# Queries of a chunked retention projected two chunks ahead, transposed beside the scores of the chunk in front

## Chip, cores and metric

One Trainium2 chip, all 8 NeuronCores, one launch. The time is the device time of the slowest core in microseconds.

## What is computed

A layer of a diffusion backbone over 4 samples of 4096 tokens with 1024 channels. Tokens are normalised and modulated, go through one wide input projection, and feed two branches: a gated depthwise convolution, and a bidirectional multi-scale retention with 8 heads. Both are projected, gated, added and projected out. The retention, per chunk of 128 tokens and head, for one direction:

```
scores = einsum('bhnid,bhnjd->bhnij', qc, kc) * dmask
inner  = einsum('bhnij,bhnjv->bhniv', scores, vc)
cross  = einsum('bhnid,hi,bhndv->bhniv', qc, q_dec, s_prev)   # state before the chunk
ret    = inner + cross                                        # both directions are added
ret_n  = (ret - mean) * rsqrt(var + EPS) * gn_w               # per head
y_b    = (silu(zb) * ret_n) @ w_b
```

q and k are rotated (2D rotary) before that.

## The kernel before

Each core takes half of one sample's sequence, 2048 tokens as 16 chunks, mirrored on every second core. The program has stages: the other half's chunks and the context are folded into a state (to about 165 us); the own chunks' keys, values and backward states are made from the last chunk to the first (`w1`, `w2`); then comes the **retention loop** (L1054 to L1086), from 252 to 473 us, in which the change lies; then the convolution branch, and the mixing and output projection.

The order of the work is written out by hand. A small recorder (`Prog`) puts every operation on the queue of its engine in program order, and derives semaphore waits from named buffers, whose names stand for byte ranges of SBUF; an engine runs its queue in order, so a waiting instruction holds up all behind it. PE's operations are groups of matmuls, DVE's and POOL's are small groups.

One turn n of the loop issues, in this order:

- `rope_load(n + 2)`, a 64 KB DMA on SP into one of three tables.
- `r_Fst(n)` (ACT, L892) stores the forward state F for chunk n; `r_Fmul(n + 1)` (POOL, L884) decays F.
- `r_sc(n)`: the scores, 8 small matmuls (L912), from kT and the transposed queries `qdT[n % 2]`; then the mask on DVE (L920) into `PT`.
- `r_q(n + 1)`: the query projection (`proj`, 8 matmuls, L560), the rotation on DVE (`rope`, L547 to L554) into `q_rb`, and two multiplications by the decays on POOL (L863, L864) into `qfb`.
- `r_norm(n - 1)`: 8 ACT instructions (L967) write the normalised rows `retn` from the two PSUM banks of chunk n - 1.
- `filler(n, 0)`, then `r_ret(n)`: 16 matmuls (L933, L934), with bn_stats and bn_aggr on DVE (L941, L948), two small steps (L951, L953) and two on POOL (L955, L957).
- for n < 3 two groups `g_zb` with `r_rtp(n - 1)` between them; later fillers, with `r_rtp` after filler 1. `r_rtp` transposes `retn` into v: on PE by way of bank P0 and an ACT copy (L981, L984) for n < 3, by a DMA transpose on SP (L974) from 3 on.
- for n = 4, 8, 12 `b1` (DVE, L1004) multiplies the transposed rows of four chunks by the SiLU gate; `wb` fillers need it.
- `r_Fadd(n + 1)` (DVE, L888).
- fillers 2 and 3, then `r_qtp(n + 1)`: the transposition of `qfb` into `qdT`: on PE by way of P0 and an ACT copy (L877, L880) for chunks 0 to 3, by a DMA transpose on SP (L870) from 4 on. Fillers 4 and 5.

Fillers are groups of eight 512-column matmuls (`mm8`, L989) for the gates `zb` and `gb` and for `wb`. They exist from chunk 4 on (and 16 to 19 are run behind the loop). An ACT instruction evacuates zb (SiLU, L996) and gb (tanh, L1013), a DVE instruction wb (L1019). Their banks come from `next_bank()`, which deals out 5, 6, 7, 0 in turn; `r_q` takes bank 5 for n < 4 and `next_bank()` later. For n < 4 scores and results rotate through the pairs (1, 2), (3, 4), (6, 7); the zb groups of turn n take the pair that the scores of turn n + 1 will write. From 4 on scores use (1, 2) and results (3, 4).

`q_rb` and `qfb` have two copies, but only chunk 0 uses copy 1: `i = 1 if n == 0 else 0`, since `retn` lies in the bytes of `qfb[1]`. The convolution stage starts with `hcg(0, 0)` (two `mm8` into P6 and P7, an ACT copy L1107 and a DVE product L1108), `r_norm(15)` and `filler(16, 0)`.

Of the kernel before, what the change touches and what calls it, by code (L numbers as in the profile page):

```python
# [7 lines left out]
BF16 = mybir.dt.bfloat16  # L8
# [6 lines left out]
NCH = 16  # L15
# [84 lines left out]
def build_program():  # L100
# [28 lines left out]
    with es:  # L129
# [4 lines left out]
        def pf(i):  # L134
            return PS[i][:, :]

        def pb(i):
            return PS[i][:, :].bitcast(BF16)

        def at(off, shape, dt):  # L140
            esz = 2 if dt == BF16 else 4
            n = int(np.prod(shape[1:]))
            lo, hi, mem = next(r for r in REG if r[0] <= off < r[1])
            assert off % 4 == 0 and off + n * esz <= hi, (off, shape)
            ap = mem[:, (off - lo) // 2:(off - lo + n * esz) // 2]
            if dt != BF16:
                ap = ap.bitcast(dt)
            if len(shape) == 3:
                ap = ap.rearrange("p (a b) -> p a b", a=shape[1])
            elif len(shape) == 4:  # L150
                ap = ap.rearrange("p (a b c) -> p a b c", a=shape[1], b=shape[2])
            return ap

        def own(name, off, nbytes, halves="lh"):
            P.alias[name] = tuple((g, h) for g in range(off // GRAN, (off + nbytes - 1) // GRAN + 1) for h in halves)

        def buf(name, off, shape, dt, halves="lh"):
            own(name, off, int(np.prod(shape[1:])) * (2 if dt == BF16 else 4), halves)
            return at(off, shape, dt)
# [3 lines left out]
        TMP = ROPE + 3 * 512  # L163
# [10 lines left out]
        EX = WGB + 16384  # L174
# [54 lines left out]
        PT = buf("PT", EX + 2048, [128, 2, 4, 128], BF16)  # L229
        q_rb = [buf(f"q_rb{i}", TMP + 10240 + i * 1024, [128, 8, 64], BF16) for i in range(2)]  # L230
        qfb = [buf(f"qfb{i}", TMP + 12288 + i * 2048, [128, 8, 128], BF16) for i in range(2)]
        retn = buf("retn", TMP + 14336, [128, 1024], BF16)

        xm = [at(XMT + b * 8192, [128, 8, 512], BF16) for b in range(4)]
        for b in range(4):
# [90 lines left out]
        def wload(name, ap, src):  # L326
            P.dma("pool", lambda e: e.dma_start(out=ap, in_=src.rearrange("p (k c) -> p k c", k=8)), name, writes=[name])
# [182 lines left out]
        for p in range(8):  # L510
            blk, j = (p // 2) % 2, 2 * (p % 2)
            n = 16 + 2 * p
# [249 lines left out]
        def put_stb(n):  # L762
            P.op("pool", lambda e: e.tensor_copy(out=st[64:128, n, :], in_=RF[64:128].rearrange("p a b -> p (a b)")),
                 reads=["R"], writes=[f"stb{n}"], half="h")
# [19 lines left out]
        def w2(ch):  # L784
            n = ch["n"]
            j = n % 2

            def f_ktp(e):
                ins = None
                kr = k_rb[j].rearrange("p h f -> p (h f)")  # L790
                for hp in range(4):
                    ins = e.transpose(out=pb(7)[:, hp * 128:(hp + 1) * 128], in_=kr[:, hp * 128:(hp + 1) * 128], identity=identb)
                return ins
            P.op("pe", f_ktp, reads=[f"k_rb{j}", "identb"], writes=["P7"])
            P.op("act", lambda e: e.activation(out=kT[:, n], in_=pb(7)[:, 0:512].rearrange("p (a b) -> p a b", a=4), func=AF.Copy),
                 reads=["P7"], writes=[f"kT{n}"])

            def f_kv(e):
                ins = None
                for h in range(8):  # L800
                    ins = e.matmul(pf(5 + h // 4)[:, (h % 4) * 128:(h % 4 + 1) * 128], lhsT=kfb[j][:, h, :],  # L801
                                   rhs=vb[:, n, h * 128:(h + 1) * 128], start=True, stop=True)
                return ins
            P.op("pe", f_kv, reads=[f"kfb{j}", f"v{n}"], writes=["P5", "P6"])
            if n < 15:
                def f_stf(e):
                    e.activation(out=st[0:64, n + 1, 0:512], in_=pf(5)[0:64, :], func=AF.Copy)
                    return e.activation(out=st[0:64, n + 1, 512:1024], in_=pf(6)[0:64, :], func=AF.Copy)  # L808
                P.op("act", f_stf, reads=["P5", "P6"], writes=[f"stf{n + 1}"])
            if n > 0:  # L810
                def f_state(e):
                    ins = None
                    for h in range(8):
                        pk_ = pf(5 + h // 4)[:, (h % 4) * 128:(h % 4 + 1) * 128]
                        ins = e.scalar_tensor_tensor(out=RF[64:128, h, :], in0=RF[64:128, h, :], scalar=dch[64:128, 8 + h:9 + h],  # L815
                                                     in1=pk_[64:128, :], op0=ALU.mult, op1=ALU.add)
                    return ins
                P.op("dve", f_state, reads=["P5", "P6", "R", "dec"], writes=["R"])
                put_stb(n - 1)
# [23 lines left out]
        def rope_load(n):  # L843
            P.dma("sp", lambda e: e.dma_start(out=ropet[n % 3], in_=rope_d[n, :, :]), f"ropet{n % 3}", writes=[f"ropet{n % 3}"])
# [3 lines left out]
        def next_bank():  # L848
            b = (5, 6, 7, 0)[bank_i[0] % 4]
            bank_i[0] += 1  # L850
            return b

        def XB(tb):
            return [f"xm{tb}_{j}" for j in range(4)]

        def r_q(n, b):
            ch = {"xm": (n // 4, n % 4)}
            i = 1 if n == 0 else 0
            proj(b, ch, wq, "wq")
            rope(b, n % 3, qc, qs, "qcs", q_rb[i], f"q_rb{i}")  # L860

            def f_qfb(e):
                e.tensor_tensor(out=qfb[i][:, :, 0:64], in0=q_rb[i], in1=qdec[:, 0:8].unsqueeze(2).broadcast_to([128, 8, 64]), op=ALU.mult)  # L863
                return e.tensor_tensor(out=qfb[i][:, :, 64:128], in0=q_rb[i], in1=qdec[:, 8:16].unsqueeze(2).broadcast_to([128, 8, 64]), op=ALU.mult)  # L864
            P.op("pool", f_qfb, reads=[f"q_rb{i}", "qdec"], writes=[f"qfb{i}"])

        def r_qtp(n):
            i = 1 if n == 0 else 0
            if n >= 4:
                P.dma("sp", lambda e: e.dma_start_transpose(out=qdT[n % 2], in_=qfb[i].rearrange("p a b -> p (a b)")),  # L870
                      f"tq{n % 2}", reads=[f"qfb{i}"], writes=[f"qdT{n % 2}"])
                return

            def f_qdtp(e):
                ins = None
                for h in range(8):
                    ins = e.transpose(out=pb(0)[:, h * 128:(h + 1) * 128], in_=qfb[i][:, h, :], identity=identb)  # L877
                return ins
            P.op("pe", f_qdtp, reads=[f"qfb{i}", "identb"], writes=["P0"])
            P.op("act", lambda e: e.activation(out=qdT[n % 2], in_=pb(0).rearrange("p (a b) -> p a b", a=8), func=AF.Copy),  # L880
                 reads=["P0"], writes=[f"qdT{n % 2}"])
# [110 lines left out]
        def g_zb(tb, c, b=None):  # L992
            b = next_bank() if b is None else b
            P.op("pe", lambda e: mm8(e, b, lambda k: wzb[:, k, c * 128:(c + 1) * 128], lambda k: xm[tb][:, k, :]),
                 reads=["wzb"] + XB(tb), writes=[f"P{b}"])
            P.op("act", lambda e: e.activation(out=sz[:, c, :], in_=pf(b), func=AF.Silu), reads=[f"P{b}"], writes=[f"sz{c}"])  # L996
# [45 lines left out]
                return  # L1042
            {"zb": g_zb, "gb": g_gb, "wb": g_wb}[g[0]](g[1], g[2])

        rope_load(0)
        rope_load(1)
        r_q(0, 1)
        w2(prev)
        g_zb(0, 0, 2)
        g_zb(0, 1, 3)  # L1050
        wload("wgb", wgb, wgb_d)
        wload("wb", wb, wb_d)
        r_qtp(0)
        for n in range(NCH):  # L1054
            if n + 2 < NCH:
                rope_load(n + 2)
            r_Fst(n)
            if n + 1 < NCH:
                r_Fmul(n + 1)
            r_sc(n)  # L1060
            if n + 1 < NCH:
                r_q(n + 1, 5 if n < 4 else next_bank())
            if n > 0:
                r_norm(n - 1)
            filler(n, 0)
            r_ret(n)
            if n < 3:
                free = PAIRS[(2 * n + 2) % 3]
                g_zb(0, 2 + 2 * n, free[0])
            filler(n, 1)  # L1070
            if n > 0:
                r_rtp(n - 1)
            if n < 3:
                g_zb(0, 3 + 2 * n, free[1])
            if n > 0 and n % 4 == 0:
                b1(n // 4 - 1)
            if n + 1 < NCH:
                r_Fadd(n + 1)
            filler(n, 2)
            filler(n, 3)  # L1080
            if n + 1 < NCH:
                r_qtp(n + 1)
            filler(n, 4)
            filler(n, 5)
            if n >= 12:
                slab_load(n - 12, wA_d[0, n - 12])  # L1086
# [352 lines left out]
```

How the kernel before makes its waits and increments, by code:

```python
        def replay(name, eng):  # L1330
            for waits, fn, inc in P.streams[name]:
                for skey, val in waits:
                    eng.wait_ge(sems[skey], val)
                if fn is None:
                    continue
                ins = fn(eng)
                ins.then_inc(sems[inc[0]], inc[1])
```

## Time and profile before

| | |
|---|---|
| median of 3 runs | 910.59 us (909.9 to 910.84) |
| profiled execution | 909.72 us |
| its span, slowest core (7) | 908.2 us |
| spans of the cores | 898.9 to 908.2 us |
| granted clock of TensorE, mean by core | 0.985 to 0.992 |
| busy on core 7 | PE 815.4 (90%), DVE 447.4, ACT 366.9, POOL 318.5 us |
| chain that ended last | PE 76%, DVE 7%, ACT 7%, DMA 5%, issue 3% |

The span is that of the slowest core from its first to its last instruction; 1.5 us of the execution lie around it. The chain is followed back from the last instruction to what released it at each step.

### The profile page before, as it was taken

The numbers are of one execution on the slowest core, as the hardware profiler recorded it, in microseconds if no ns is written. First come the engines' busy times: TensorE is split into PE (matmuls) and PEld (weight loads), VectorE is DVE, ScalarE is ACT, GpSimd is POOL, SyncE is SP. The second block draws the span as 40 slices with busy tenths as digits, with TensorE's granted clock in tenths as the row PEclk, the third lists the DMA queues.
The fourth block names the chain that finished last, engine by engine and source line by source line (L and its number), as shares of the span: only waits on it lengthen the run. The fifth ranks groups of instructions, "written<-read, shape, count | busy, mean of one in ns | idle before, by whom it ended". The sixth has DMA issues, their size and how long they took to land.

```text
span 908.2 us, 14424 instructions; the slowest of 8 cores (898.9 to 908.2 us)
## 1 busy us (share of the span) xinstructions
PE 815.4 (90%) x4656; PEld 394.1 (43%) x4656; DVE 447.4 (49%) x1057; ACT 366.9 (40%) x653; POOL 318.5 (35%) x337
## 2 busy tenths in 40 slices
PE   0179999989975999998989999999999999999995
PEld 0145455545543444344444444444444444444442
DVE  3467515656766755666624424442364511343435
ACT  3499556677556434434323212222122211122122
POOL 0046325454567354444510123202242233233341
PEclk9999999989999899999999999999999999999998
DMA  8987603930074134132451362244006070034233
GB/s 245 292 258 189 158 12 100 179 113 7 10 115 96 32 48 48 33 51 52 71 91 25 64 123 41 53 93 93 1 1 139 27 160 0 23 107 150 72 115 139
DMA packets 49824, 82.33 MB, mean 91 GB/s; under 512 B 29259, under 2 KB 35531, under 8 KB 48086
## 3 DMA queue, kind: packets, MB, share of 16 engines
q1 hardware_dynamic: 44422, 54.14, 21.5%
q0 software_dynamic: 5328, 27.27, 17.0%
q8 instruction: 38, 0.62, 0.3%
q14 instruction: 36, 0.29, 0.1%
HBM read 93.72 MB, written 8.39 MB: 112 GB/s over the span
## 4 chain that ended last, share of the span: by engine, by line
PE 76%; DVE 7%; ACT 7%; DMA 5%; issue 3%; POOL 1%; SPq 1%; DVEq 0%; ACTq 0%; POOLq 0%
PE P L989 51%; PE P L560 12%; PE P L1253 6%; DMA wt<-ada_w 4%; ACT tm L967 2%; DVE vb L1004 2%; PE P L676 2%; PE P L456 1%; DVE tm L815 1%; DVE cm L941 1%; ACT st L892 1%; PE P L620 1%; PE P L933 1%; PE P L934 1%; PE P L801 1%
## 5 line engine op out<-in xcount | busy, mean ns | idle before, releaser
L989 PE MATMUL P<-xmt,vb 128*128 128x512 bf16 x1280 | 283.1, 379 | 2.7 <-DVE wt L1152 1.8
L989 PEld LDWEIGHTS P<-xmt,vb 128*128 128x128 bf16 x1280 | 124.5, 98 | 152.5 <-issue 3.6
L560 PE MATMUL P<-wt,xmt 128*128 128x512 bf16 x688 | 163.0, 389 | 5.7 <-ACT xmt L482 3.4
L989 PE MATMUL P<-xmt,wt 128*128 128x512 bf16 x512 | 118.3, 383 | 1.5 <-ACT tm L967 1.5
L560 PEld LDWEIGHTS P<-wt,xmt 128*128 128x128 bf16 x688 | 65.8, 100 | 84.3 <-issue 15.0
L1155 POOL TENSOR_TENSOR kz<-tm,wt 128x1024 bf16<-128x1024 f32 x16 | 45.7, 2857 | 161.3 <-DVE wt L1152 161.3
L989 PEld LDWEIGHTS P<-xmt,wt 128*128 128x128 bf16 x512 | 49.7, 99 | 59.3 <-issue 4.4
L1232 DVE SCALAR_TENSOR_TENSOR tm<-tm,P 128x512 f32<-128x512 f32 x32 | 22.0, 688 | 87.5 <-PE P L989 87.5
L989 PE MATMUL P<-vb,wt 128*128 128x512 bf16 x256 | 60.0, 387 | 5.5 <-DVE vb L1004 5.5
L1234 POOL TENSOR_TENSOR st<-st,tm 128x512 bf16<-128x512 bf16 x32 | 39.8, 1245 | 65.8 <-DVE tm L1232 65.8
L1108 DVE TENSOR_TENSOR wt<-P,wt 128x512 f32<-128x512 f32 x32 | 22.2, 693 | 80.9 <-ACT wt L1107 60.0
L989 PE MATMUL P<-kz,vb 128*128 128x512 bf16 x256 | 60.1, 379 | 0.0
L1107 ACT ACTIVATE wt<-P 128x512 f32<-128x512 f32 x32 | 19.1, 597 | 94.0 <-PE P L989 94.0
L1253 PE MATMUL P<-wt,st 128*128 128x512 bf16 x256 | 55.9, 379 | 0.7 <-POOL st L1234 0.7
L815 DVE SCALAR_TENSOR_TENSOR tm<-tm,cm,P 64x128 f32<-64x128 f32 x120 | 33.8, 370 | 34.0 <-ACT st L808 21.8
L1223 ACT ACTIVATE tm<-P 128x512 f32<-128x512 f32 x32 | 19.0, 595 | 77.0 <-PE P L989 77.0
L1013 ACT ACTIVATE kz<-P 128x512 f32<-128x512 f32 x32 | 19.2, 600 | 71.2 <-PE P L989 37.9
L955 POOL TENSOR_TENSOR cm<-cm 128x8 f32<-128x8 f32 x16 | 37.2, 2324 | 30.6 <-DVE cm L953 30.6
L1151 ACT ACTIVATE tm<-P 128x512 f32<-128x512 f32 x32 | 18.9, 592 | 70.9 <-PE P L989 70.9
L967 ACT ACTIVATE tm<-P,cm 128x128 bf16<-128x128 f32 x128 | 46.0, 457 | 0.8 <-POOL cm L957 0.8
L1019 DVE SCALAR_TENSOR_TENSOR st<-kz,P 128x512 bf16<-128x512 f32 x32 | 22.0, 686 | 44.9 <-PE P L989 44.9
L996 ACT ACTIVATE kz<-P 128x512 f32<-128x512 f32 x32 | 19.0, 597 | 57.8 <-PE P L989 51.2
(163 smaller groups left out, 1109.7 us busy)
## 6 DMA issues: line engine op xcount, KB each, us to landing
kz<-x SPq DMA_DIRECT2D x24, 512.0 KB, 8.1
wt<-x SPq DMA_DIRECT2D x24, 512.0 KB, 4.3
vb<-w_conv POOLq DMA_DIRECT2D x16, 512.0 KB, 7.4
out<-wt SPq DMA_DIRECT2D x15, 512.0 KB, 3.6
st<-ada_w SPq DMA_DIRECT2D x2, 2048.0 KB, 13.9
wt<-ada_w SPq DMA_DIRECT2D x2, 2048.0 KB, 28.6
vb<-w_mix POOLq DMA_DIRECT2D x8, 512.0 KB, 8.7
cm<-rope SPq DMA_DIRECT2D x33, 64.0 KB, 3.2
```

The source lines that it names most:

```text
L560: ins = e.matmul(pf(bank)[:, 0:wid], lhsT=lhs_x(ch, k), rhs=w[:, k, c0_:c0_ + wid], start=(k == 0), stop=(k == 7))
L815: ins = e.scalar_tensor_tensor(out=RF[64:128, h, :], in0=RF[64:128, h, :], scalar=dch[64:128, 8 + h:9 + h], in1=pk_[64:128, :], op0=ALU.mu ...
L955: P.op("pool", lambda e: e.tensor_tensor(out=rstd8, in0=rstd8, in1=neghalf, op=ALU.pow), reads=["rstd8", "neghalf"], writes=["rstd8"])
L967: ins = e.activation(out=retn[:, h * 128:(h + 1) * 128], in_=o, func=AF.Identity, scale=rstd8[:, h:h + 1], bias=nmr8[:, h:h + 1])
L989: ins = e.matmul(pf(bank), lhsT=lhs(k), rhs=rhs(k), start=(k == 0), stop=(k == 7))
L1013: P.op("act", lambda e: e.activation(out=sig[c % 2], in_=pf(b), func=AF.Tanh, scale=0.5), reads=[f"P{b}"], writes=[f"sig{c % 2}"])
L1019: P.op("dve", lambda e: e.scalar_tensor_tensor(out=mb[:, tb, c * 512:(c + 1) * 512], in0=sig[c % 2], scalar=1.0, in1=pf(b), op0=ALU.add, o ...
L1108: P.op("dve", lambda e: e.tensor_tensor(out=cb[:, 1 + tb * 512:1 + (tb + 1) * 512], in0=pf(pb_), in1=h_sb[tb % 2], op=ALU.mult), reads=[f" ...
L1155: P.op("pool", lambda e: e.tensor_tensor(out=bufA[:, ct, hf * 1024:(hf + 1) * 1024], in0=c0[hf], in1=t1[hf], op=ALU.mult), reads=[f"c0{hf} ...
L1232: P.op("dve", lambda e: e.scalar_tensor_tensor(out=td[i % 2], in0=sig2[i % 3], scalar=1.0, in1=pf(b), op0=ALU.add, op1=ALU.mult), reads=[f ...
L1234: P.op("pool", lambda e: e.tensor_tensor(out=mb[:, tb, ct * 512:(ct + 1) * 512], in0=mb[:, tb, ct * 512:(ct + 1) * 512], in1=td[i % 2], op ...
L1253: ins = e.matmul(pf(pp[hv]), lhsT=mb[:, tb, k * 512 + j * 128:k * 512 + (j + 1) * 128], rhs=wo[hv][:, k, :], start=(k == 0), stop=(k == 7))
```

## The change

`retn` moves to bytes of its own. Chunk n uses copy `(n + 1) % 2` of `q_rb` and `qfb`. Turn n transposes the queries of chunk n + 1 right behind the scores of chunk n, and then projects those of chunk n + 2; chunk 1's are projected ahead of the loop. Rope tables are loaded three chunks ahead. Ahead of the loop, one zb group goes in front of `w2(prev)`.

```diff
-        retn = buf("retn", TMP + 14336, [128, 1024], BF16)
+        retn = buf("retn", EX + 4096, [128, 1024], BF16)
...
         def r_q(n, b):
-            i = 1 if n == 0 else 0
+            i = (n + 1) % 2
...
         def r_qtp(n):
-            i = 1 if n == 0 else 0
+            i = (n + 1) % 2
...
-        rope_load(0)
-        rope_load(1)
+        for n in range(3):
+            rope_load(n)
         r_q(0, 1)
+        g_zb(0, 0, 2)
         w2(prev)
-        g_zb(0, 0, 2)
         g_zb(0, 1, 3)
+        r_qtp(0)
+        r_q(1, 5)
         wload("wgb", wgb, wgb_d)
         wload("wb", wb, wb_d)
-        r_qtp(0)
         for n in range(NCH):
-            if n + 2 < NCH:
-                rope_load(n + 2)
+            if n + 3 < NCH:
+                rope_load(n + 3)
             r_Fst(n)
             if n + 1 < NCH:
                 r_Fmul(n + 1)
             r_sc(n)
             if n + 1 < NCH:
-                r_q(n + 1, 5 if n < 4 else next_bank())
+                r_qtp(n + 1)
+            if n + 2 < NCH:
+                r_q(n + 2, 5 if n < 4 else next_bank())
             if n > 0:
                 r_norm(n - 1)
             filler(n, 0)
...
             filler(n, 3)
-            if n + 1 < NCH:
-                r_qtp(n + 1)
             filler(n, 4)
```

## Rows read from the trace of the kernel before

**Rows 1.** The page, part 1: busy us, share of the span, instructions.

```profile
PE 815.4 (90%) x4656; PEld 394.1 (43%) x4656; DVE 447.4 (49%) x1057; ACT 366.9 (40%) x653; POOL 318.5 (35%) x337
```

**Rows 2.** Waits of PE, 245 to 475 us: waiting line, releaser, total, times, longest.

```profile
PE P L912 <- DMA tm<-tm: 5.7, 1, 5.7
PE P L989 <- DVE vb L1004: 5.5, 3, 2.1
PE P L933 <- ACT tm L967: 5.0, 5, 2.4
```

**Rows 3.** Stretches: length, busy PE, PEld, DVE, ACT, POOL, granted clock, DMA, GB/s.

```profile
275.73:285.25 9.52, 7.63 (x64) 4.34 (x65) 6.67 (x25) 6.73 (x14) 6.41 (x5) 1.00 0.65 139
285.25:295.38 10.13, 3.73 (x41) 2.35 (x41) 6.67 (x25) 5.76 (x11) 7.14 (x7) 0.92 0.16 35
295.38:311.33 15.95, 14.29 (x72) 6.47 (x73) 11.18 (x33) 5.89 (x13) 6.45 (x6) 0.83 0.21 38
```

**Rows 4.** Timeline of PE, prologue and sc(0): start, us, instructions, idle before, releaser.

```profile
250.69 0.61 PE L801 MATMUL P<-vb,tm 128*128 128x128 bf16 x8 [2.08 <-DVE tm L815]
251.13 3.62 PE L989 MATMUL P<-xmt,wt 128*128 128x512 bf16 x16
254.91 0.61 PE L877 MATMUL P<-cm,tm 128*128 128x128 bf16 x8 [0.16 <-POOL tm L864]
257.12 0.40 PE L912 MATMUL P<-tm,kz 64*128 64x128 bf16 x8 [1.60 <-ACT tm L880]
257.45 1.90 PE L560 MATMUL P<-wt,xmt 128*128 128x512 bf16 x8
```

**Rows 5.** Timelines of DVE and POOL, turn 1: rope, Fadd, qfb, last normalisation step.

```profile
268.29 0.69 DVE L547 TENSOR_TENSOR tm<-P,cm 128x512 bf16<-128x512 f32 x1 [0.61 <-PE P L560]
272.97 1.21 DVE L888 TENSOR_TENSOR tm<-tm,st 64x1024 f32<-64x1024 f32 x1
...
271.51 1.04 POOL L864 TENSOR_TENSOR tm<-tm,cm 128x512 bf16<-128x512 bf16 x1
275.83 0.20 POOL L957 TENSOR_TENSOR cm<-cm 128x8 f32<-128x8 f32 x1
```

**Rows 6.** Timeline of ACT around sc(2) (275.73).

```profile
274.06 0.60 ACT L996 ACTIVATE kz<-P 128x512 f32<-128x512 f32 x1 [0.66 <-PE P L989]
274.56 1.02 ACT L880 ACTIVATE tm<-P 128x1024 bf16<-128x1024 bf16 x1
275.48 1.04 ACT L892 ACTIVATE st<-tm 64x1024 bf16<-64x1024 f32 x1
276.42 2.87 ACT L967 ACTIVATE tm<-P,cm 128x128 bf16<-128x128 f32 x8
```

**Rows 7.** Timeline of PE, turn 8: wb behind b1(1).

```profile
368.94 3.55 PE L989 MATMUL P<-vb,wt 128*128 128x512 bf16 x8 [2.15 <-DVE vb L1004]
```

**Rows 8.** Timelines of POOL, ACT and PE: normalisation of chunk 3, r_ret(4).

```profile
295.20 0.21 POOL L957 TENSOR_TENSOR cm<-cm 128x8 f32<-128x8 f32 x1
...
295.56 2.90 ACT L967 ACTIVATE tm<-P,cm 128x128 bf16<-128x128 f32 x8 [0.85 <-POOL cm L957]
...
301.71 0.22 PE L933 MATMUL P<-vb,ex 128*128 128x128 bf16 x1
```

**Rows 9.** Timelines of ACT and DVE, turn 8: norm(7), b1(1).

```profile
355.82 2.87 ACT L967 ACTIVATE tm<-P,cm 128x128 bf16<-128x128 f32 x8
...
363.29 5.39 DVE L1004 SCALAR_TENSOR_TENSOR vb<-vb,cm,kz 128x512 bf16<-128x512 bf16 x8 [0.38 <-DMA vb<-tm]
```

**Rows 10.** Timelines of PE and DVE, turn 14: q(15) and the mask.

```profile
443.30 1.90 PE L560 MATMUL P<-wt,xmt 128*128 128x512 bf16 x8
443.75 1.28 DVE L920 TENSOR_TENSOR ex<-P,tm 128x512 bf16<-128x512 f32 x2
```

**Rows 11.** Timelines of PE and DVE: filler(16,0) behind hcg(0,0), and hcg's product.

```profile
476.63 1.89 PE L989 MATMUL P<-xmt,wt 128*128 128x512 bf16 x8
477.71 0.69 DVE L1108 TENSOR_TENSOR wt<-P,wt 128x512 f32<-128x512 f32 x1 [5.17 <-ACT wt L1107]
```

## Prediction

> **What bounds the kernel now.** The page first: PE is busy for 90% of the span [rows 1], so only waits of PE are worth anything, and work added to another engine costs only where PE comes to wait for it. The waits of PE in the retention loop come next [rows 2]: 5.7 us once, where the scores (L912) wait for a DMA transpose; 5.5 us in three waits for b1 (L1004); 5.0 us in five waits of r_ret for the normalisation (L967). The view by stretches, cut at the starts of the scores of chunks 2 to 5 [rows 3], shows a second price of the long wait: the granted clock is 0.92 and then 0.83, and 1.2 GHz after the wait. The scores, eight projection and eight gb matmuls took 6.33 us from 295.38 to r_ret at 301.71, where the same work takes 0.33 + 1.74 + 1.74 us at 2.4 GHz (257.12 to 257.45, and half of a pair's 3.62 less its drain): 2.5 us more [rows 3, 4, 8]. After the loop PE has nearly no waits; what the loop gains or loses is kept to the end.
>
> So I follow PE, DVE, POOL and ACT through chunks 0 to 4, with core 7's durations, then chunk 14 and the first work behind the loop. Handoffs as the rows show them: about 0.1 us from a PE end to ACT or DVE (0.2 for a projection), 0.15 from ACT or POOL to PE. A group of eight 512-column matmuls holds PE for 1.74 us [rows 4].
>
> **Prologue: 0 us.** zb(0,0) goes ahead of w2 and fills the 2.08 us wait of L801; but r_qtp(0) at 254.91 waits for POOL's qfb(0) (idle 0.16), and the chain behind that stays. PE idles just ahead of it instead, 1.9 us. q(1) then fits between r_qtp(0) and sc(0), in the 1.60 us that PE waits for the copy (L880): it runs 255.36 to 257.10, and sc(0) starts at 257.10 as before [rows 4].
>
> **Chunk 0: the new wait.** In program order sc(0) is followed by r_qtp(1), which needs qfb(1), which needs the rope of the q(1) that PE has only just finished. The same chain in chunk 1 of before: the rope starts at 268.29, qfb ends at 271.51 + 1.04 = 272.55, 4.26 us later [rows 5]. After: rope(1) at 257.45, qfb(1) done at 261.71, r_qtp(1) at 261.86. sc(0) has ended at 257.5: PE idles 4.35 us, and q(2), r_ret(0) and both zb groups, which filled this place, stand behind it. Then 0.45 + 1.74 + 0.89 + 3.48 and 0.16 of drain give 268.58; sc(1) writes the banks that the last zb used, so it waits for its SiLU (0.6, as at 274.06 [rows 6]) and starts at 269.43, at full clock. The mask waits behind rope(1) on DVE (to 260.7), under the idle. The loads of wgb and wb are issued some 7 us later and are first used at 298 and 314; that leaves each over 30 us to land, and in before PE never waited for either, so I take nothing for it [rows 2].
>
> **The clock.** PE came out at 1.2 GHz after idling 5.70 and 2.15 us, and at full clock after 2.08 [rows 2, 4, 7]; 4.35 lies between. The price of a fall is 2.5 us by chunk 4 [rows 3, 8] and 1.7 by the eight matmuls that took 3.55 where eight others take 1.90 [rows 4, 7]. Here I take about 2.1 for q(2) (266.25 instead of 264.2) and 2.5 for sc(1): 271.95, against 265.88 before.
>
> **Chunk 1.** rope(2) starts at 266.45; in before Fadd ended 5.9 us after the rope's start and POOL's last step for the normalisation 7.74 us after it [rows 5], so Fadd(1) ends at 272.35, POOL at 274.2, Fst(1) runs to 273.55, the copy of qdT(2), now ahead of norm(0) on ACT, to 274.45, and norm(0) (2.87) to 277.25. The zb group behind r_ret(1) needs norm(0)'s banks: 277.4. PE idled since 275.5, 1.9 us. zb, r_rtp, zb, drain and SiLU are 4.95 us: sc(2) at 282.35, before 275.73.
>
> **Chunks 2 and 3: slower periods.** In before ACT sets the period: SiLU 274.06, copy 274.56, Fst 275.48, norm 276.42 (2.87), then zb, and sc(3) is 9.52 us after sc(2) [rows 3, 6]. Taking r_qtp from behind the zb groups does not shorten this ring: SiLU, Fst, copy and norm all remain, and the copy now waits for scores and transposes that can start only after the SiLU (0.6 + 0.15 + 0.33 + 0.61 + 0.1 = 1.79 us from SiLU start to copy start, where before it was 0.5 and Fst 0.94). The period, from one zb to the next: 4.18 (zb, r_rtp, zb, handoff: 1.74 + 0.45 + 1.74 + 0.25) + 1.79 + 0.92 (from the copy's start to the next ACT start, as 274.56 to 275.48) + 2.87 + 0.15 = 9.9 us. sc(3): 292.25, before 285.25.
>
> **Chunk 4: what the change gains.** tq(4) is issued at once when qfb(4) is ready, about 8 us before sc(4) needs it; the 5.7 us wait and the slow clock ahead of r_ret(4) go. What is late next is norm(3): r_ret(4) writes the banks that it reads. From sc(3), L547 is 2.4 us away, then bn, POOL's pow and norm; norm(3) ran 295.56 to 298.46 = sc(3) + 13.2, with POOL ready at 295.41 [rows 8]. Chunk 3 has the same order up to there, so r_ret(4) = 292.25 + 13.35 = 305.6, before 301.71. That saves 3.1 us of chunk 3's 16.46. But PE idles 4.9 us ahead of it and runs slow after it. b1(0) then hangs on the DMA transpose of chunk 3: in chunk 8, where r_ret waited for norm(7) (to 358.69, so r_ret at 358.83), b1 started at 363.29 and wb at 368.94, 10.1 us after r_ret; in chunk 4 of before it was 9.62, to 311.33 [rows 3, 7, 8, 9]. With the slow clock under bn I take 10.65: wb(0,0) at 316.25, before 311.33: **+4.9 us**.
>
> **Chunks 5 to 13: 0.** PE's waits there are norm behind the last SiLU on ACT, and b1; sc never waits for tq after chunk 4 [rows 2]. The same groups stand between them. The second qfb and the retn of its own take away no wait that PE has. On SP tq and the rope load pass ahead of tr; tq's inputs are ready a chunk earlier, so tr is not held.
>
> **Chunk 14: -1.55.** q(15) is gone from it, 1.74 us; the gb group in front of r_ret would then end at 445.04, and the mask ends at 445.03 and is seen 0.15 later, so about 0.2 us of it comes back as a wait [rows 10].
>
> **Behind the loop: +1.95.** Chunk 14 no longer takes a bank, so filler(16,0) gets P7 in place of P0, and hcg(0,0) has just written P7. PE must wait for ACT's copy of P6 (L1107, 0.6) and the product on DVE, 477.71 + 0.69 = 478.4, hence 478.6 instead of 476.63 [rows 11].
>
> **Sum** against the profiled execution's 909.72: 4.9 - 1.55 + 1.95 = +5.3, 915.0. The median of the runs is 0.87 above it: **915.9 us**.
>
> **Rivals.** (a) *A second fall of the clock*, in the 1.9 us ahead of zb in chunk 1, or ahead of r_qtp(0): 2.15 fell and 2.08 did not, so it is near; by the 2.5 and 1.74 of the terms above 917.6 with one, 919.5 with more. For it: the idle is within 0.3 us of those.
> (b) *No fall after chunk 0's wait*: sc(1) at 269.43 and the ring gives wb(0,0) at 314.1, +2.7 in place of +4.9: 913.7. Against it stand the rows of shorter waits that fell.
> (c) *The small end*: as (b), and no wait on P7 behind the loop: +2.7 - 1.55 = +1.15, 911.7, within 0.2%. The count of banks speaks against it: 82 calls ahead of filler(16,0) now, 83 before, by four banks in turn.
> (d) *Faster*: r_qtp(1)'s wait stays hidden and the transfer to chunk 4 is pure gain: 5.7 and 2.5 us fall away at sc(4), 902.4. It decides only if PE has other work between sc(0) and r_qtp(1), and if norm(3) ends before PE asks for its banks. For it: the one long wait of the loop is exactly what is moved [rows 2]. Against: norm(3) ends at 298.46 in before, where nothing of the change can hurry it, and PE is in order. The Trainium skill, "DMA: Bandwidth & Descriptors", Rules for kernel authors, says to issue a DMA early, compute, and wait late, so that its fixed cost overlaps. By that rule alone this change gains, and the sum would be that of (d). No row here contradicts it for tq(4); it says nothing of the PE transposes of chunk 1.
>
> **Chances.** Forecast 0.42, (a) 0.25, (b) 0.14, (c) 0.10, (d) 0.09. The range leaves out (d) alone: 911.5, below (c), to 920.2, above (a)'s second figure; it takes in the bounds of a fall (1.7 to 2.5 us). A measurement of this kernel can tell about 0.2%, 1.8 us: faster 0.09, same 0.10, slower 0.81.
>
> **What would show it.** PE's waits: r_qtp (L877's line) in chunk 0 for POOL, over 4 us, with the clock at 0.5 behind it; no wait of L912 for a DMA; r_ret(4) waiting some 5 us for L967; sc(2) to sc(3) 9.9 us; a wait of some 1.8 us for DVE L1108's line after hcg(0,0). Wrong if r_qtp(1) waits under 2 us, or if r_ret(4) starts before 303.

## The result and the profile after

The changed kernel takes 913.32 us (median of its runs, lowest 912.39), the kernel before beside it 910.8. The ratio is 1.0033, interval 1.0023 to 1.0042: **slower by 2 to 4 us**, inside the range and on the predicted side. The prediction had +5.3, so the sign and the places are right and the size is not. The profiled execution took 912.93 us, 3.2 more than before's 909.72. In some executions of most kernels here a few cores ran at a lower clock and took some 10 to over 100 us longer; ratios and spans leave them out, but two milder ones (924.5 and 924.9 us) are in e2_qtp_late's ratio and widen it.

The page, part 1, of the kernel after (core 0, its slowest): PE is about as busy as before [rows 1].

```profile
PE 816.8 (90%) x4656; PEld 395.1 (43%) x4656; DVE 448.8 (49%) x1057; ACT 367.1 (40%) x653; POOL 320.2 (35%) x337
```

Its longest waits of PE from 240 to 480 us (waiting line, releaser, total us, times, longest) answer to [rows 2]:

```profile
PE P L933 <- ACT ex L967: 9.8, 6, 4.8
PE P L877 <- POOL tm L864: 6.2, 2, 4.3
PE P L989 <- ACT ex L967: 4.0, 2, 2.5
PE P L989 <- DVE vb L1004: 3.8, 3, 1.9
PE P L912 <- ACT kz L996: 2.5, 3, 0.8
PE P L989 <- DVE wt L1109: 1.8, 1, 1.8
```

The 5.7 us of L912 for a DMA are gone: no wait of the scores names a DMA. In their place stand a new wait of L877 (the transposition of the queries) for POOL, a wait of L933 for the normalisation that has grown to 4.8 us, waits of the zb groups (L989) for it, and one of 1.8 us behind the loop. The one long wait has become several waits for other engines.

The stretches from sc(0) to r_ret(4), cut at the starts of the scores (length; busy PE, PEld, DVE, ACT, POOL; granted clock; DMA share; GB/s), answer to [rows 3]:

```profile
256.20:270.58 14.38, 9.28 (x57) 4.78 (x57) 7.52 (x29) 2.83 (x4) 7.20 (x8) 0.76 0.58 96
270.58:281.52 10.94, 7.63 (x64) 4.30 (x65) 8.06 (x26) 6.99 (x14) 9.38 (x7) 1.00 0.98 154
281.52:291.49 9.97, 7.63 (x65) 4.33 (x66) 6.66 (x25) 6.87 (x14) 6.34 (x5) 1.00 0.78 162
291.49:304.77 13.28, 7.62 (x65) 4.06 (x66) 10.72 (x31) 8.83 (x20) 9.61 (x9) 0.93 0.13 26
```

Of the three whole turns (the fourth stretch ends at r_ret(4)) turn 0 is the only one with a clock below 1.00. The timeline of PE on the same core (start, us, instructions, idle before and its releaser) shows where:

```profile
253.93 0.61 PE L877 MATMUL P<-cm,tm 128*128 128x128 bf16 x8 [1.89 <-POOL tm L864]
254.37 1.89 PE L560 MATMUL P<-wt,xmt 128*128 128x512 bf16 x8
256.20 0.40 PE L912 MATMUL P<-tm,kz 64*128 64x128 bf16 x8
260.86 1.01 PE L877 MATMUL P<-cm,tm 128*128 128x128 bf16 x8 [4.26 <-POOL tm L864]
261.66 3.62 PE L560 MATMUL P<-wt,xmt 128*128 128x512 bf16 x8
...
270.58 0.40 PE L912 MATMUL P<-ex,kz 64*128 64x128 bf16 x8 [0.84 <-ACT kz L996]
...
276.62 1.89 PE L989 MATMUL P<-xmt,wt 128*128 128x512 bf16 x8 [2.47 <-ACT ex L967]
...
304.77 0.27 PE L933 MATMUL P<-vb,ex 128*128 128x128 bf16 x1 [4.75 <-ACT ex L967]
...
477.60 1.89 PE L989 MATMUL P<-xmt,wt 128*128 128x512 bf16 x8 [1.76 <-DVE wt L1109]
```

Read it from the top. q(1) (L560) fills the time that PE once spent waiting for the copy ahead of sc(0). r_qtp(1) then stands idle for 4.26 us, because POOL's qfb(1) hangs on the projection that has only just ended; behind it q(2) takes 3.62 us in place of 1.89, the same eight matmuls at 1.2 GHz. At 276.62 PE idles 2.47 us and the matmuls behind it take 1.89: no fall. At 304.77 r_ret(4) waits 4.75 us for norm(3). At 477.60 filler(16, 0) waits for the product that reads bank P7.

**All eight cores.** The slowest core alone misleads here, so the same landmarks were read on every core of the profiled execution: starts of the scores, of hcg(0, 0), of the halo's product that follows filler(16, 0) and its neighbours (called "halo" below), and the end. Means of the eight cores in us:

| stretch | before | after | difference |
|---|---|---|---|
| turns 0 and 1 | 18.60 | 24.93 | +6.3 |
| turn 2 | 9.52 | 9.96 | +0.4 |
| turns 3 and 4 | 27.78 | 25.71 | -2.1 |
| turn 8 | 17.24 (16.1 to 18.4) | 16.56 | -0.7 |
| turn 14 | 13.41 | 11.96 | -1.45 |
| sc(15) to hcg(0, 0) | 16.17 (15.1 or 16.8) | 15.77 | -0.4 |
| hcg(0, 0) to halo | 17.26 | 19.18 | +1.9 |
| sc(0) to halo, all turns | 231.61 | 235.88 | +4.3 |
| halo to the end | 417.73 | 418.38 | +0.65 |

Ahead of hcg(0, 0) the range is a fall of the clock behind r_ret(15)'s wait of 2.38 us for norm(14), which five cores had in before and three in after. In turn 8 it is two things. b1(1) waits for a DMA transpose that lands late on some cores, by 0 to 1.29 us in before, so PE's wait for b1(1) is 1.74 to 3.05 us there (1.67 to 2.40 in after); and on three cores of before and two of after the clock fell behind it. The timelines of DVE and PE of before, core 1, the longest of these waits, with no fall:

```profile
362.98 5.39 DVE L1004 SCALAR_TENSOR_TENSOR vb<-vb,cm,kz 128x512 bf16<-128x512 bf16 x8 [1.29 <-DMA vb<-tm]
...
368.62 1.89 PE L989 MATMUL P<-vb,wt 128*128 128x512 bf16 x8 [3.05 <-DVE vb L1004]
```

The mean span rose by 4.4 us (904.2 to 908.6), the slowest core's by 3.2 (908.2 to 911.4), because the spread between cores shrank: before, the slowest stood 4.0 us above the mean, after, 2.8. The other executions agree: the slowest stands 3.6 us above the mean in the executions of before beside e1 to e4, and 2.7 in those of after.

### The profile page after: what moved, and what is told of

Its sections match the earlier page's. It is cut to its first block, busy times and chain, and to the rows that moved or that the text cites. A ratio compares the mean times of both kernels' runs of the same rounds, so it can differ in the third digit from the quotient of the medians.

```text
span 911.4 us, 14412 instructions; the slowest of 8 cores (905.7 to 911.4 us)
## 1 busy us (share of the span) xinstructions
PE 816.8 (90%) x4656; PEld 395.1 (43%) x4656; DVE 448.8 (49%) x1057; ACT 367.1 (40%) x653; POOL 320.2 (35%) x337
## 4 chain that ended last, share of the span: by engine, by line
PE 75%; DVE 7%; ACT 6%; DMA 4%; issue 4%; POOL 2%; SPq 1%; POOLq 0%; DVEq 0%; ACTq 0%
PE P L989 52%; PE P L560 11%; PE P L1254 6%; DMA wt<-ada_w 4%; ACT ex L967 2%; PE P L676 2%; PE P L456 1%; DVE tm L815 1%; DVE vb L1004 1%; DVE tm L547 1%; DVE xmt L475 1%; PE P L933 1%; POOL kz L631 1%; PE P L934 1%; ACT st L892 1%
## 5 line engine op out<-in xcount | busy, mean ns | idle before, releaser
L989 PE MATMUL P<-xmt,vb 128*128 128x512 bf16 x1280 | 284.8, 381 | 3.0 <-DVE wt L1153 2.2
L989 PEld LDWEIGHTS P<-xmt,vb 128*128 128x128 bf16 x1280 | 124.9, 98 | 154.2 <-issue 6.1
L560 PE MATMUL P<-wt,xmt 128*128 128x512 bf16 x688 | 163.1, 390 | 4.6 <-ACT xmt L482 2.3
L989 PE MATMUL P<-xmt,wt 128*128 128x512 bf16 x512 | 118.5, 383 | 5.7 <-ACT ex L967 4.0
L560 PEld LDWEIGHTS P<-wt,xmt 128*128 128x128 bf16 x688 | 66.2, 100 | 82.4 <-issue 13.5
L989 PEld LDWEIGHTS P<-xmt,wt 128*128 128x128 bf16 x512 | 49.5, 99 | 63.4 <-issue 8.7
L989 PE MATMUL P<-vb,wt 128*128 128x512 bf16 x256 | 58.3, 379 | 3.8 <-DVE vb L1004 3.8
L989 PE MATMUL P<-kz,vb 128*128 128x512 bf16 x256 | 60.1, 379 | 0.0
L1152 ACT ACTIVATE tm<-P 128x512 f32<-128x512 f32 x32 | 18.9, 592 | 70.7 <-PE P L989 70.7
L967 ACT ACTIVATE ex<-P,cm 128x128 bf16<-128x128 f32 x128 | 46.0, 459 | 1.0 <-POOL cm L957 0.8
```

Source lines behind the costliest of these rows:

```text
L560: ins = e.matmul(pf(bank)[:, 0:wid], lhsT=lhs_x(ch, k), rhs=w[:, k, c0_:c0_ + wid], start=(k == 0), stop=(k == 7))
L967: ins = e.activation(out=retn[:, h * 128:(h + 1) * 128], in_=o, func=AF.Identity, scale=rstd8[:, h:h + 1], bias=nmr8[:, h:h + 1])
L989: ins = e.matmul(pf(bank), lhsT=lhs(k), rhs=rhs(k), start=(k == 0), stop=(k == 7))
```

## The experiments

Seven versions were run. Two more were planned and have no time: e6 with the transpositions of chunks 2 and 3 beside the scores, and e6 with a second gb group ahead of r_ret(4). Each of the seven is told by its edit, by what was expected of it, and by what it showed. "Sum" is the stretch from sc(0) to the halo, mean of eight cores, as in the table; 231.6 before, 235.9 after.

### e1_bank: the bank taken back

```diff
             if n + 2 < NCH:
                 r_q(n + 2, 5 if n < 4 else next_bank())
+            elif n == 14:
+                next_bank()
```

> Changed kernel with one unused bank dealt out in chunk 14, so that filler(16,0) gets P0 again. Theory (the prediction's): the wait of PE for the product of hcg(0,0) (1.8 us) goes, hcg(0,0) to the halo matmuls takes 17.3 us instead of 19.2 on all cores, the rest stays, and the ratio to the kernel before falls from 1.0033 by 0.0021 to about 1.0012. Rival: the 1.9 us were hidden, since PE waits for norm(15) or b1(3) a little later; then the stretch to the halo stays near 19 us and the ratio near 1.003.

Measured: ratio 1.0034 to before (1.0022 to 1.0045). The wait behind hcg(0, 0) is gone, hcg to halo takes 17.26 us as before, and the sum is 233.7, 2.2 less than after (1.9 of it here, the rest in turns 8 and 9). So **the count of banks is the cause of the 1.8 us**, and its price to the halo is the predicted one. The ratio did not fall, which the expectation missed. One reason is the yardstick: the kernel before has a median of 909.0 us beside e1 and of 910.7 beside after, taken as the ratios are. Over its executions the mean span of e1's cores is 907.7 us, 1.2 less than after's 908.9. The other reason is that halo to the end took 419.4 on average, against 418.4 after and 417.7 before. At about 727 us PE waits for a DVE product (L1153 in after, L1152 in before, L1155 here). The timelines of PE at that place, first of this version, core 0:

```profile
726.28 6.97 PE L989 MATMUL P<-xmt,vb 128*128 128x512 bf16 x24 [2.17 <-DVE wt L1155]
```

and of the kernel before, core 0:

```profile
725.73 5.34 PE L989 MATMUL P<-xmt,vb 128*128 128x512 bf16 x24 [1.81 <-DVE wt L1152]
```

The wait is 2.17 us in place of 1.81, and the 24 matmuls behind it take 6.97 us in place of 5.34: the clock fell. In e1 it fell so on six of eight cores, in after on one, its slowest (core 0, 420.0 us from the halo to the end where the other seven took 418.1 to 418.2). About half of what the bank gives back on the mean (1.0 of 1.9 us) is lost 250 us later, in a place that the change never touches. Both waits are 2.17 us long; why more cores fell in e1 is open, and so is what makes the wait 0.36 longer than before.

### e3_buffers: the buffers alone

```diff
-        retn = buf("retn", TMP + 14336, [128, 1024], BF16)
+        retn = buf("retn", EX + 4096, [128, 1024], BF16)
...
-            i = 1 if n == 0 else 0
+            i = (n + 1) % 2
```

made in the kernel before, in `r_q` and `r_qtp`, its order kept.

> Kernel before with the buffers alone changed: retn in its own bytes, both copies of q_rb and qfb in turn. Theory: no wait of PE goes, since none was for these buffers: every turn of the loop as before to 0.05 us, ratio 1.000. Rival: the single copy held POOL or SP up (tq has to land before the next qfb), and the 5.7 us wait for tq(4) or the waits for norm get shorter: ratio under 0.999.

Measured: ratio 1.0014 (0.9996 to 1.0031), no difference that can be told; sum 230.7, turns 0 to 2 within 0.01 us of before's, turns 3 and 4 together 0.13 less. A second copy of qfb and a `retn` of its own take away no wait that PE has, as was predicted. The waits that the change makes come from its order. The 0.9 us by which this sum lies under before's are turn 8 and the stretch ahead of hcg(0, 0) (32.55 us, before 33.41), so these two vary by that much with no change of the order.

### e4_pe_busy: work put into the idle

```diff
+            if n == 0:
+                P.op("pe", lambda e: (mm8(e, 6, lambda k: wzb[:, k, 0:128], lambda k: xm[0][:, k, :]),
+                                      mm8(e, 7, lambda k: wzb[:, k, 0:128], lambda k: xm[0][:, k, :]))[1],
+                     reads=["wzb"] + XB(0), writes=["P6", "P7"])
             if n + 1 < NCH:
                 r_qtp(n + 1)
```

Two groups of eight matmuls whose results nobody reads stand ahead of r_qtp(1). Nothing is left out.

> Changed kernel with 16 unneeded matmuls of 512 columns (3.45 us) between the scores of chunk 0 and r_qtp(1), written to P6 and P7 before the zb groups of that turn write them. Theory: they lie inside the 4.3 us wait, r_qtp(1) starts as long after sc(0) as now (4.66 us), but at full clock: turn 0 takes 12.3 us instead of 13.7 to 14.6, and the sum to the halo falls by 1.5 to 2 us on every core, though PE does more. Rival: the clock is low there for another reason (the whole prologue's load), the granted clock stays at 0.5 behind the wait and turn 0 stays near 13.9 us or grows.

Measured: ratio 1.0041 (1.0027 to 1.0056), sum 234.8. PE in turns 0 and 1, core 6, whose span is the longest:

```profile
262.70 0.61 PE L877 MATMUL P<-cm,tm 128*128 128x128 bf16 x8 [0.70 <-POOL tm L864]
263.15 1.89 PE L560 MATMUL P<-wt,xmt 128*128 128x512 bf16 x8
...
276.76 2.98 PE L989 MATMUL P<-xmt,wt 128*128 128x512 bf16 x7 [2.90 <-ACT ex L967]
```

The last row has 7 of its 8 matmuls: the record of the first is missing, and that makes the idle look 0.38 us longer than it was. Core 2 has all eight:

```profile
274.41 3.44 PE L989 MATMUL P<-xmt,wt 128*128 128x512 bf16 x8 [2.52 <-ACT ex L967]
```

The two stretches of core 6, columns as above:

```profile
258.04:270.22 12.18, 10.54 (x71) 5.34 (x73) 7.40 (x29) 2.84 (x4) 7.11 (x7) 1.00 0.50 86
270.22:282.75 12.53, 8.79 (x64) 4.60 (x66) 8.30 (x26) 6.99 (x14) 9.54 (x7) 0.86 0.99 155
```

With PE at work in the wait, q(2) takes 1.89 us at a clock of 1.00, and turn 0 is 12.18 us in place of 13.97: the slow clock's share of turn 0 is 1.8 us on the mean (1.5 to 2.4 by core, as after's turn 0 took 13.67 to 14.58), where the prediction took 2.1 to 2.5, and the wait proper is the rest of its growth from 8.76, 3.4 us. But in turn 1, behind a wait of 2.52 us, the clock fell on seven of eight cores (0.86 on core 6). After's wait at that place was about as long (2.26 to 2.53 us), and there no core fell. Turn 1 takes 12.46 us in place of 10.96, so at its end 0.3 us of the 1.8 are left; the rest of the sum's 1.1 lies in turns 8 and 9, where after's cores lost time and this version's did not. The expectation, 1.5 to 2 us on every core, missed. **A fall was postponed to the next gap**; only core 7, which had no fall, kept the gain (turn 1 11.06, its sum 232.4).

### e2_qtp_late: the first three transpositions at their old place

```diff
-            if n + 1 < NCH:
+            if 3 <= n < NCH - 1:
                 r_qtp(n + 1)
...
             filler(n, 3)
+            if n < 3:
+                r_qtp(n + 1)
```

> Changed kernel, but for chunks 1 to 3 the transposition by PE is put back to the end of the turn; queries stay two chunks ahead, and the DMA transpose from chunk 4 on stays beside the scores. Theory: the 4.3 us wait in turn 0 and the slow clock behind it go; r_ret(0) now waits some 1.5 us for the mask, which stands behind rope(1) on DVE, so turn 0 takes 10.3 us (13.9 now, 8.8 before), turn 1 9.85 and turn 2 9.5 as before the change; turns 3 and 4 together stay at 25.7. Scores of chunk 0 to halo: 230.6 us (235.9 now, 231.6 before, means of the cores); ratio about 0.9975. Rival 1: the place of the transposition is not what costs, the lost time is that of the slow clock and of waits for norm that only move; then the sum stays within 1 us of 235.9. Rival 2: with the queries two chunks ahead the copy is all that sc(1) waits for, and turns 1 and 2 fall under 9 us.

Measured: ratio 1.007 (1.003 to 1.0111), an interval that takes in after's 1.0033; the mean span of the profiled execution is 908.5 us, after's 908.6; sum 234.6. The theory, which wanted 230.6, missed, and the rival was right that the lost time moves. Turn 0 fell to 9.98 us, and turn 1 rose from 10.96 to 15.4. The timelines of DVE, then POOL, core 5:

```profile
261.71 2.36 DVE L554 TENSOR_TENSOR tm<-tm 128x512 bf16<-128x512 bf16 x1 [0.17 <-DVE tm L551]
```

```profile
261.87 1.92 POOL L884 TENSOR_TENSOR tm<-tm,cm 64x1024 f32<-64x1024 f32 x1
264.34 1.04 POOL L863 TENSOR_TENSOR tm<-tm,cm 128x512 bf16<-128x512 bf16 x1 [0.56 <-DVE tm L554]
```

and of PE:

```profile
273.23 3.57 PE L989 MATMUL P<-xmt,wt 128*128 128x512 bf16 x8 [2.52 <-ACT ex L967]
```

The addition L554 of rope(2) took 2.36 us; all 48 of core 7 of the kernel before took 0.42 to 0.43. It ends at 264.07, 0.28 us after POOL's L884, the decay of F, which runs from 261.87 to 263.79. In this order q(1) has been projected ahead of the loop, so POOL works off qfb(1) and two weight loads before it comes to L884, and L884 lands beside rope(2). The normalisation behind rope(2) on DVE is late, PE idles 2.52 us for norm(0), and the eight matmuls after it take 3.57 us. The Trainium skill, "SBUF — State Buffer", Who interferes with whom, states that a VectorE instruction with two inputs in SBUF contends with a GpSimd instruction that reads SBUF. The trace agrees: L554 is the one step of the rope whose inputs both lie in SBUF, and the one that is stretched; L549 and L551, which read PSUM, kept their 0.41 us beside L884 (e8's rows below). It is no single case. In after and all versions but e3, 160 additions L554 on the eight cores took 0.50 to 2.37 us; each of them overlaps L884 and ends 0.28 to 0.30 us after it, and none that overlaps L884 kept its 0.43. Rope(3) met L884 in e2 as well and took 1.64 us, a part of the same turn 1.

### e8_fmul_first: the same, with POOL's queue put right

```diff
         r_qtp(0)
-        r_q(1, 5)
         wload("wgb", wgb, wgb_d)
         wload("wb", wb, wb_d)
+        r_Fst(0)
+        r_Fmul(1)
+        r_q(1, 5)
```

on top of e2; the loop skips `r_Fst(0)` and `r_Fmul(1)`.

> As e2 (transposition by PE at the end of the turn), with the weight loads, r_Fst(0) and r_Fmul(1) issued ahead of q(1), so that on POOL the decay of F no longer runs beside the rope of q(2). Theory: in e2 the last step of rope(2) (DVE, L554, bf16 from SBUF) took 2.36 us instead of 0.43 because POOL's L884 was running, and everything behind it (bn, pow, norm(0), the next zb) came 2.3 us later, which made an idle of 2.5 us and a fall of the clock. Now L554 takes 0.43 us again, turn 1 falls from 15.4 to about 10.5 us, turn 0 stays at 10.0, and the stretch from the scores of chunk 0 to the halo falls from 234.6 to 229.7 us. Rival: L554 waits for POOL's results by a semaphore, or the place of q(1) alone (two ropes between bn(0) and its chunk) holds turn 1 back: turn 1 stays above 14 us.

One execution, 908.04 us beside 909.97 of before (median), too few for a ratio; sum 231.2, 3.4 less than e2's, where 229.7 was expected. The timelines of POOL, then DVE, core 2:

```profile
256.63 1.89 POOL L884 TENSOR_TENSOR tm<-tm,cm 64x1024 f32<-64x1024 f32 x1 [2.14 <-ACT st L892]
...
256.72 0.41 DVE L549 TENSOR_TENSOR tm<-P,cm 128x256 bf16<-128x256 f32 x1
257.06 0.41 DVE L551 TENSOR_TENSOR tm<-P,cm 128x256 bf16<-128x256 f32 x1
257.64 1.17 DVE L554 TENSOR_TENSOR tm<-tm 128x512 bf16<-128x512 bf16 x1 [0.17 <-DVE tm L551]
...
261.44 0.43 DVE L554 TENSOR_TENSOR tm<-tm 128x512 bf16<-128x512 bf16 x1 [0.17 <-DVE tm L551]
```

rope(2)'s addition is back at 0.43 us, and turn 1 at 10.32 in place of 15.4. L884, now from 256.63 to 258.52, stretches rope(1)'s instead, by 0.7 us, about what turn 0 lost (10.71 in place of 9.98). So of e2's 15.4 us, **5.1 came from what stood in front of L884 on ACT and POOL**, with the fall of the clock that followed; turns 0 and 1 together gained 4.3. The bank was left as in the change: hcg to halo 19.18.

### e6_behind_ret: the transpositions where nothing waits for them

```diff
             r_ret(n)
+            if n in (1, 2):
+                r_qtp(n + 1)
```

on top of e8's order ahead of the loop; r_qtp(1) stays behind the fillers of turn 0, from turn 3 on they stand beside the scores, and e1's line is in.

> As e8, but r_qtp(2) and r_qtp(3) stand right behind r_ret of their turn, so that ACT copies between norm and the SiLU, and the bank of filler(16,0) is put back. Theory: in turns 1 and 2 ACT sets the period in the ring SiLU, copy, Fst, norm, zb; with the copy under the two zb groups a turn takes 8.7 us (turn 2; 9.5 before, 9.96 in the changed kernel), turn 1 about 9.7; chunk 0 to halo: 226 us, against 231.6 before, ratio about 0.994. Rival: the copy is not in the ring (PE or DVE sets it); turn 2 stays at 9.5.

Measured: 904.61 us, **ratio 0.9939 (0.9927 to 0.9952)**, faster than both kernels; sum 227.8, where 226 was expected. Turns 1 and 2 take 9.39 and 8.86 us; after had 10.96 and 9.96, and e8, from which it differs there by the place of these two transpositions alone, 10.32 and 9.52. The timeline of ACT in turn 2 shows the difference. The kernel after, core 0:

```profile
280.78 0.60 ACT L996 ACTIVATE kz<-P 128x512 f32<-128x512 f32 x1 [0.66 <-PE P L989]
281.27 1.04 ACT L892 ACTIVATE st<-tm 64x1024 bf16<-64x1024 f32 x1
282.62 1.02 ACT L880 ACTIVATE ex<-P 128x1024 bf16<-128x1024 bf16 x1 [0.31 <-PE P L877]
283.55 2.90 ACT L967 ACTIVATE ex<-P,cm 128x128 bf16<-128x128 f32 x8
```

This version, core 4:

```profile
275.58 0.60 ACT L996 ACTIVATE kz<-P 128x512 f32<-128x512 f32 x1 [0.66 <-PE P L989]
276.07 1.04 ACT L892 ACTIVATE st<-tm 64x1024 bf16<-64x1024 f32 x1
277.24 2.90 ACT L967 ACTIVATE ex<-P,cm 128x128 bf16<-128x128 f32 x8
279.99 1.06 ACT L880 ACTIVATE ex<-P 128x1024 bf16<-128x1024 bf16 x1
```

From SiLU to the normalisation it is 2.77 us in the one and 1.66 in the other (2.36 in before [rows 6]). The zb group of PE waits for the normalisation, and the next SiLU for that group: these make the ring that sets the period, as the prediction had it. The copy of the queries (L880) was in it; behind the normalisation it is out of it, 1.1 us per turn against after, 0.7 to 0.9 against e8. Its price in the ring was the prediction's reason why chunks 2 and 3 would not get faster; that it need not be in the ring the prediction did not see.

Against before the version still loses 0.8 us in turns 0 to 2 (28.96, before 28.12). It wins 2.2 in turns 3 and 4 (25.61), 1.45 by q(15), and about 1 in turn 8 and ahead of hcg(0, 0). These make 3.8 us of the sum. The ratio stands for 5.5, since the slowest core moved closer to the mean as well: over the executions the mean span fell by 4.1 us against before's, the slowest core's by 5.2. Its largest wait is that of r_ret(4) for norm(3), still 4.4 us.

### e7_lead_late: no lead until turn 2

The order of before up to turn 2, but with zb(0, 0) still ahead of w2, and r_q cut in two (projection, rest), then:

```diff
             r_ret(n)
+            if n == 2:
+                r_qp(4, 5)
+            if n == 3:
+                r_q(5, 5)
...
                 r_Fadd(n + 1)
+            if n == 2:
+                r_q(4, 5, False)
+            if n < 3:
+                r_qtp(n + 1)
             filler(n, 2)
```

`r_q(n + 1, 5)` beside the scores for n < 3, none in turn 3 but the above, `r_q(n + 2)` from turn 4, and e1's line.

> Turns 0 and 1 in the order of the kernel before. The second chunk of lead is taken in turns 2 and 3: q(4) is projected behind r_ret(2) and rotated behind Fadd(3), q(5) comes behind r_ret(3); from turn 4 on as the changed kernel; the bank of filler(16,0) is put back. Theory: turns 0 and 1 take 8.76 and 9.84 us again, turn 2 about 10.5; the DMA transpose of chunk 4 lands early, norm(3) comes as early as before, and r_ret(4) waits for it alone: turns 3 and 4 together 24 to 24.5 us (27.8 before, 25.7 in the changed kernel). Chunk 0 to halo: 227.5 us, ratio about 0.9955. Rival: the gain at chunk 4 is only a shift, turns 3 and 4 stay at 25.7 or above, since b1 and the slow clock take it back; the ratio is then 0.999 or more.

Measured: ratio 0.9994 (0.9979 to 1.001), no difference to before; sum 230.8, where the theory wanted 227.5. The timeline of PE in turn 3 and ahead of r_ret(4), core 1:

```profile
289.89 0.26 PE L936 MATMUL P<-vb,ex 128*128 128x128 bf16 x1 [1.65 <-DVE ex L923]
...
291.55 3.62 PE L560 MATMUL P<-wt,xmt 128*128 128x512 bf16 x8
...
302.44 0.26 PE L936 MATMUL P<-vb,ex 128*128 128x128 bf16 x1 [1.98 <-ACT ex L970]
```

r_ret(3) waits 1.65 us for the mask, 1.31 after an earlier wait for the copy, since no projection stands between them any more, and q(5) behind it takes 3.62 us: the clock again, in a place with two short gaps. r_ret(4) waits 1.98 in place of 4.75, but that wait was shortened by being late for it, not by an earlier norm(3): turns 3 and 4 together take 26.0, after 25.7. On six cores turn 0 lost 1.3 to 2.4 us as well: with zb(0, 0) ahead of w2 PE idles 1.89 us ahead of r_qtp(0) and 1.60 ahead of sc(0) with 0.61 us of work between them, and behind the second of these gaps the clock fell. The rival, that removing q from beside the scores uncovers the mask, is what happened.

## Why the prediction was right and wrong

**The wait of r_qtp(1): right.** Predicted idle 4.35 us, measured 4.26; turn 0 predicted 14.85, measured 14.38 on core 0 and 13.97 on the mean. The fall of the clock behind it came on all eight cores, and cost 1.8 us on the mean by e4, 2.2 on core 0, where 2.5 was taken. The rule that the term and rival (a) leaned on, that 2.15 fell and 2.08 did not, was read on core 7 alone and does not hold: behind the same 2.08 us the clock fell on cores 0, 2 and 4 of before. The row of core 0:

```profile
247.78 0.61 PE L801 MATMUL P<-vb,tm 128*128 128x128 bf16 x8 [2.08 <-DVE tm L815]
248.44 5.09 PE L989 MATMUL P<-xmt,wt 128*128 128x512 bf16 x15
```

Those 15 matmuls took 5.09 us where 16 took 3.62 on core 7 [rows 4]. At 4.26 us this did no harm.

**Turns 1 and 2, the ring on ACT: right.** Predicted 10.4 and 9.9, measured 10.94 and 9.97 [rows 3 give 9.52 for turn 2 of before]. Half a microsecond of turn 1 is the stretched addition: L554 beside L884 took 0.90 us there, and zb waited 2.47 us for norm(0) where 1.9 was predicted. Rival (a) had this gap as the place of a second fall; on none of the eight cores did the clock fall there. Its other place, ahead of r_qtp(0), idled 1.89 us, and the matmuls behind it took their 1.89 us at full clock on all eight too.

**Chunk 4: right.** r_ret(4) came 13.28 us after sc(3), predicted 13.35, idle 4.75, predicted 4.9; wb(0, 0) came 10.61 after it, predicted 10.65. From sc(0) to wb(0, 0) it is 59.18 us on core 0, 54.21 on core 7 of before: **+4.97, predicted +4.9**; the means of the eight cores are 58.79 and 54.09, +4.7. The transfer is off the path, as rival (d) wanted: no wait of L912 names a DMA, where it was 5.70 us before; norm(3) took its place, as the argument against (d) said.

**Chunk 14 and the bank: right.** -1.45 for -1.55, +1.92 for +1.95, and e1 shows the bank to be the cause.

**The base of the sum, and "0" for chunks 5 to 13 and for all behind the halo: wrong.** This is the step that failed. Each term was worked out on core 7 of before and added to core 7's time, as if the slowest core and its luck stayed. Core 7 was the slowest in that execution because it reached sc(0) last (257.12 us; the cores range from 251.3) and because it had a late b1(1) and two falls of the clock: its turn 8 took 18.2 us where the least took 16.1, and sc(15) to hcg(0, 0) took 16.8 where three cores took 15.1. Cores 4 and 5 had the same falls, but cores 0, 3 and 6 had neither. The sum of zero for these stretches kept all of it in the new kernel. Which core is slowest changes from one execution to the next: beside e1 to e4 seven different cores of before were it.

On the mean of the cores the terms come out: +4.7 to wb(0, 0), -1.45 and +1.92 make +5.2, where +5.3 was predicted. The sum grew by 4.3 only, 0.9 less than these terms, which comes from turns 8 and 9 and the stretch ahead of hcg(0, 0). e3, which has before's order, shows 0.9 less in turn 8 and ahead of hcg(0, 0) too, so this is no work of the new order that the runs can show. The mean span rose by 4.4 us. The slowest core's rose by 3.2, since the slowest of after is another one (0), with a sum of 235.2 us against 233.3 of before's core 7 (+1.9), a start of the scores 0.9 earlier, and 2.3 more behind the halo. Those 2.3 us, 0.36 of a longer wait at 727 us and the fall behind it, were not in the prediction at all. The fall among them set only 0.2 us of the 3.2, since core 6 of after, which did not have it, ran 911.2 us to core 0's 911.4. Why the transpose that b1(1) waits for lands later on some cores is open.

## What to carry to other kernels

Projecting further ahead moves a wait only if nothing in order stands in front of the new place: count for every queue what is put ahead (here PE in front of a chain just started, POOL's two loads in front of the decay, ACT's copy in front of the normalisation), and put the step where its input is old and where its evacuation lies outside the ring that sets the period; e6 does so for chunks 2 and 3, puts chunk 1's transposition back behind the zb groups, clears POOL's queue and restores the bank, and together these turned 1.003 into 0.994. Taking one call out of a rotation of banks shifts all that follow, so count the calls up to the next collision. And work a sum out on the mean or on several cores: the slowest one of an execution can owe its place to falls of the clock or a late transfer, and that does not carry over.

## What the runs showed of the hardware

- **The length of a gap did not decide whether the clock fell.** Behind 4.26, 4.75 and 5.7 us it fell on all eight cores. Between 2 and 3 us it went either way. Behind the wait for norm(0), 2.52 us, it fell on eight cores in e2 and seven in e4, and on none in after, where that wait was 2.26 to 2.53. In turn 8 of before it fell behind 2.14, 2.15 and 2.57 (cores 4, 7, 5) and not behind 2.62 and 3.05 (cores 2, 1). Filling one gap sent the fall to the next (e4).
- **A VectorE addition with both inputs in SBUF ended 0.28 to 0.30 us after the GpSimd multiplication that it overlapped**, 160 times of 160, and so took up to 2.37 us in place of 0.43. VectorE steps that read PSUM kept their 0.41 beside it.
- **A wait 250 us behind the last changed instruction was 1.81 us in before, e3, e6 and e8, and 2.17 in after, e1, e2, e4 and e7.** Of the 40 core traces with 2.17, 17 fell in clock there; of the 32 with 1.81, none. What makes the difference was not found.
